# An mLSTM and pooling encoder block on eight cores: the depthwise convolution in 32x32 tiles, and three orders changed

### What is the reference?

```python
h = rms_norm(x, norm_pre_g)
u_a, z_a, q, k, v, o, z_b, gates, g_a, g_b = split(h @ w_in)
y_a = pool_mix(multiscale_pool(u_a)) * silu(z_a)
# depthwise, 5 taps over time, 1024 channels of q and 1024 of k
qk = silu(centred_depthwise_conv(concat([q, k]), conv_qk_w, conv_qk_b))
q, k = split(qk)                       # 4 heads of 256
h_fwd = mlstm_direction(q, k, v, i_pre[0], f_pre[0])   # chunks of 128 tokens
h_bwd = flip(mlstm_direction(flip(q), flip(k), flip(v), ...))
hb = rms(h_fwd + h_bwd) * mlstm_norm_g
y_b = hb * sigmoid(o) * silu(z_b)
out = (sigmoid(g_a) * (y_a @ Wa) + sigmoid(g_b) * (y_b @ Wb)) @ w_out
return x + rms_norm(out, norm_post_g)
```

### Which lines change?

The convolution works in 32x32 tiles: one C item covers all four channel blocks (lanes: two of k, two of q) over 512 tokens, with 5 x 16 matmuls into four banks. A head so has 16 Q and 4 C items, in new orders and new places; `pass2` holds items of the head after next. The pre-convolution tiles of q and k are separate, and the host rolls channels so that the rotated tiles meet again. ScalarE gives each of the four lanes' banks back with an increment of its own, and takes the later lanes in later steps. In a forward step the output gate's product stands ahead of the numerators, its two activations ahead of `tmp`; VectorE weighs the next scores right behind the state, and multiplies the gate at the step's end. At the start, x is loaded through 8 buffers for 4, the constants come in pieces, and more items stand under the loading; the weight loads are put at other places.

```diff
...
+    def q4(g):
+        return [("Q", ci, g) for ci in (2, 3, 0, 1)]
+
+    def conv(g):
+        return [("C", 0, g)]
+
+    def needs(g):
+        return sorted({g, min(g + 1, NG - 1), max(g - 1, 0)})
+
+    order_x = q4(0) + q4(1) + conv(0) + q4(2) + conv(1) + q4(3) + conv(2) + conv(3)
+    order_o = [("Q", ci, g) for a in (0, 2) for c0 in (2, 0) for g in (a, a + 1) for ci in (c0, c0 + 1)] + [u for g in range(NG - 1, -1, -1) for u in conv(g)]
+    order_b = q4(3) + q4(2) + conv(3) + q4(1) + conv(2) + q4(0) + conv(1) + conv(0)
+    order_f = q4(3) + q4(2) + q4(1)[:2] + conv(3) + q4(1)[2:] + conv(2) + q4(0) + conv(1) + conv(0)
+    BACK_ALL = (0, 1, 2, 3, 3, 4, 4, 5, 6, 6, 7, 7, 8, 9, 9, 10, 10, 11, 12, 14)
+    BACK = (0, 1, 2, 3, 4, 6, 6, 7, 8, 9, 11, 14)
+    AHEAD = 2 * NG
+    U_AHEAD, U_BACK = 8, 14
+    U_FWD = (4, 5, 6, 7, 9, 10, 11, 12, 14, 15)
+    UNDER = {4: 1, 5: 1, 6: 1, 7: 1, 8: 1, 9: 1, 10: 1, 11: 1, 12: 2, 13: 1, 14: 1, 15: 2}
+    def order_of(H):
+        return order_x if H == 0 else (order_o, order_b, order_f, order_f)[H % NH]
 
     def item_of(H, k):
-        return (items0 if H % NH == 0 else items)[k]
+        return order_of(H)[k]
...
-    V_AT = {t: 3 + t // 2 for t in range(NT)}
-    U_AT = {3: 1, 4: 1, 5: 1, 6: 2, 7: 1, 8: 2, 9: 1, 10: 2, 11: 2, 12: 2, 13: 2, 14: 2, 15: 2, 16: 3}
-    G_AT = NT // 2 + 3
...
+    def back_items(P, i):
+        if P % NH == 0:
+            return [k for k in range(NI) if BACK_ALL[k] == i]
+        if P % NH < NH - 1:
+            return [AHEAD + j for j in range(NI - AHEAD) if BACK[j] == i]
+        return []
...
+    def ahead_items(P, t):
+        return [t // 2] if P % NH < NH - 2 and t % 2 == 1 else []
+
...
-        RINGS = {"under": (ps_u0, ps_u1), "first": (ps_u0, ps_u1, ps_b, ps_nc), "out": (ps_u0, ps_u1),
-                 "end": (ps_u0, ps_u1, ps_nb, ps_nc), "back": (ps_u0, ps_u1, ps_nb, ps_nc), "ahead": (ps_u0, ps_u1)}
+        RINGS = {"begin": (ps_u0, ps_u1, ps_na, ps_nb), "out": (ps_u0, ps_u1), "late": (ps_u0, ps_u1, ps_s, ps_p),
+                 "end": (ps_nb, ps_nc, ps_b, ps_na), "back": (ps_u0, ps_u1, ps_nb, ps_nc), "ahead": (ps_u0, ps_u1)}
...
+        N_LANES = {"Q": 1, "C": 4}
+        under_slots = [t for t in sorted(UNDER) for _ in range(UNDER[t])]
+
+        def lane_places(H, k):
+            c = item_of(H, k)[0] == "C"
+            if H == 0 and k >= K0:
+                return [("first", 0, k)] * (4 if c else 1)
+            if H == 0:
+                t = under_slots[k]
+                late = ("x", 0, t + 1) if t + 1 < NT else ("first", 0, K0)
+                return [("x", 0, t)] * 2 + [late] * 2 if c else [("x", 0, t)]
+            if H % NH == 0:
+                t, sq = out_slots[k], H // NH - 1
+                late = ("o", sq, t if out_slots[min(k + 1, NI - 1)] == t else t + 1)
+                return [("o", sq, t)] * 2 + [late] * 2 if c else [("o", sq, t)]
+            if H % NH > 1 and k < AHEAD:
+                return [("f", H - 2, 2 * k + 1)]
+            i = BACK_ALL[k] if H % NH == 1 else BACK[k - AHEAD]
+            return [("b", H - 1, min(i + d, NT - 1)) for d in ((0, 0, 1, 2) if c else (0,))]
...
+        LANES = ((2, 0, 0), (3, 1, 1), (0, 2, 2), (1, 3, 3))
...
-                        for oh in range(2):
-                            for ih in range(2):
-                                rows, s = slice(ih * 64, ih * 64 + 64), (oh + ih) % 2
-                                ins = e.matmul(banks[ih][oh * 64:oh * 64 + 64, :], diag[rows, ci + s, j, :], qkpre[rows, s, col],
+                        for ci, bk, turn in LANES:
+                            for r in range(4):
+                                rows, o = slice(r * 32, r * 32 + 32), (r + turn) % 4 * 32
+                                ins = e.matmul(banks[bk][o:o + 32, :], diag[rows, ci, j, :], qk_pre[ci][rows, col],
                                                start=(j == 0), stop=(j == 4))
                 ins.then_inc(p_un, 1)
...
-                    if t == 0:
-                        out_gate(sq, h, t)
+                    out_gate(sq, h, t)
...
-                    if t > 0:
-                        out_gate(sq, h, t)
-                    if h + 1 < NH:
-                        if NT + t in in_step:
-                            item(H + 1, in_step[NT + t])
-                    else:
-                        u_unit(sq, NT + t)
+                    for k in ahead_items(h, t):
+                        item(H + 2, k)
+                    for j in u_step(h, NT + t):
+                        u_unit(sq, j)
...
+            def items_at(place):
+                for H, k, lane in lane_lists.get(place, []):
+                    kind, ci, g = item_of(H, k)
+                    n = H * NI + k
+                    e.wait_ge(p_un, n + 1)
+                    if kind == "Q":
+                        e.copy(qk_pre[ci][:, 2 + g * 512:2 + (g + 1) * 512], item_banks[n][0]).then_inc(a_un, 1)
+                    else:
+                        cl, bk, _ = LANES[lane]
+                        cg = (0 if cl < 2 else 8) + (H % NH) * 2 + cl % 2
+                        act(qkt[H % 2][:, cl, g * 512:(g + 1) * 512], item_banks[n][bk], AF.Silu, bias=par[:, P_CB + cg:P_CB + cg + 1]).then_inc(a_un, 1)
...
+                    e.wait_ge(p_b, n_b(sq, h, True, t) + 1)
+                    e.wait_ge(v_g, n)
+                    act(tgs[:, 0, :], ps_b[:, 0:256], AF.Tanh, scale=0.5)
+                    act(tgs[:, 1, :], ps_b[:, 256:512], AF.Silu).then_inc(a_b, 1)
                     e.wait_ge(v_rr, n + 1)
                     if n >= 2:
                         e.wait_ge(v_h, n - 1)
                     act(tmp[:, t % 2, :], ps_nb[:, 0:256], AF.Identity, scale=rr[:, t % 2, 1 - t % 2, :]).then_inc(a_tmp, 1)
-                    e.wait_ge(p_b, n_b(sq, h, True, t) + 1)
-                    e.wait_ge(v_g, n)
-                    act(tgs[:, 0, :], ps_b[:, 0:256], AF.Tanh, scale=0.5)
-                    act(tgs[:, 1, :], ps_b[:, 256:512], AF.Silu).then_inc(a_b, 1)
-                    if h + 1 < NH:
-                        if NT + t in in_step:
-                            item(H + 1, in_step[NT + t])
-                    else:
-                        u_evac(sq, NT + t)
+                    items_at(("f", H, t))
...
                     if t < NT - 1:
                         state(H, True, t)
+                        weigh(H, t + 1)
                     e.wait_ge(p_num, n + 1)
                     den = ps_n.rearrange("p (a b) -> p a b", a=3)[:, k2:k2 + 2, 256:257]
                     at = [GC * 2 * NH * NT + h * NT + t, (GC * 2 + 1) * NH * NT + h * NT + NT - 1 - t, (GC * 2 + 2) * NH * NT + h * NT + t]
                     a, b = at[k2:k2 + 2]
                     clv = gx.rearrange("p g h t -> p (g h t)")[:, a:b + 1:b - a].unsqueeze(2)
                     e.scalar_tensor_tensor(dd[:, k2], den, -1.0, clv, ALU.mult, ALU.max).then_inc(v_da, 1)
-                    if t > 0:
-                        gate(H, t - 1)
                     e.wait_ge(v_da, n + 1)
                     e.tensor_tensor(dd[:, k2], dd[:, k2], den, ALU.max).then_inc(v_db, 1)
                     e.wait_ge(v_db, n + 1)
                     e.reciprocal(rr[:, k2], dd[:, k2]).then_inc(v_rr, 1)
-                    if t < NT - 1:
-                        weigh(H, t + 1)
                     y_tile(H, t)
                     if t + 2 < NT - 1:
                         k_scale(H, True, t + 2)
@@ -1287,6 +1349,7 @@
                         e.wait_ge(v_y, n - 5)
                         e.wait_ge(a_hs, n - 5)
                     e.scalar_tensor_tensor(hst[:, t % 6, :], ps_nf[k2][:, 0:256], rr[:, k2, k2, :], tmp[:, k2, :], ALU.mult, ALU.add).then_inc(v_h, 1)
+                    gate(H, t)
...
-                n = sq * NT + t
-                if n >= 4:
-                    e.wait_ge(v_xn, n - 3)
-                e.dma_start(out=xin[:, t % 4, :], in_=x_d[sq, t * 128:(t + 1) * 128, :]).then_inc(x_ld[t % 4], 16)
+                if t >= 8:
+                    e.wait_ge(v_xn, t - 7)
+                e.dma_start(out=xin_at(t), in_=x_d[sq, t * 128:(t + 1) * 128, :]).then_inc(x_ld[t % 8], 16)
...
-                    e.dma_start(out=cst[:, 0:512], in_=cst_d[:, 0:512]).then_inc(c_in[0], 16)
+                    e.dma_start(out=cst[:, 0:128], in_=cst_d[:, 0:128]).then_inc(c_in[0], 16)
+                if t == 5:
+                    e.dma_start(out=cst[:, 128:512], in_=cst_d[:, 128:512]).then_inc(c_in[5], 16)
...
```

More of the change, by code:

```diff
@@ L108, in build @@
     y_d = dt("y", [NSEQ, S, D], F32, "ExternalOutput")
[L111 to L125, removed]
@@ L138, in n_item, with last_q @@
     def n_item(H, u):
-        return H * NI + item_at[0 if H % NH == 0 else 1][u]
-    V_AT = {t: 3 + t // 2 for t in range(NT)}
-    U_AT = {3: 1, 4: 1, 5: 1, 6: 2, 7: 1, 8: 2, 9: 1, 10: 2, 11: 2, 12: 2, 13: 2, 14: 2, 15: 2, 16: 3}
-    G_AT = NT // 2 + 3
[L145 to L148, removed]
+        return H * NI + order_of(H).index(u)
+    def last_q(H, half):
```

(107 more changed lines are left out.)

193 lines of the change are left out of this document (101 added, 92 removed).

### What does the profiler show before the change?

The page is one execution under the profiler, slowest core; times in us unless marked ns, Lnnn a source line. Parts: engine busy times, 40 slices in busy tenths (PEclk is TensorE's granted clock), DMA queues, the critical chain, the costliest instruction groups (busy, mean ns, idle before and its releaser), DMA issues.

```text
span 1724.3 us, 33884 instructions; the slowest of 8 cores (1713.6 to 1725.3 us)
## 1 busy us (share of the span) xinstructions
PE 1630.8 (95%) x10166; PEld 862.5 (50%) x10354; DVE 801.4 (46%) x2078; ACT 748.3 (43%) x1649; POOL 370.6 (21%) x589
## 2 busy tenths in 40 slices
PE   4889999999999999999988899999999999999998
PEld 3445555555555444444443455555565554444443
DVE  4336748475464322222434584664736542111246
ACT  4665555645443233333344555555554421111123
POOL 3202203031131123332111030221302211222221
PEclk9999999999999999999999999999999999999998
DMA  7932322224021534343963322241230160212247
GB/s 193 187 78 49 70 39 44 38 57 81 14 38 25 110 80 88 97 91 81 259 200 99 65 41 45 43 70 21 61 58 13 34 99 4 49 28 46 41 159 240
DMA packets 121006, 135.25 MB, mean 78 GB/s; under 512 B 91136, under 2 KB 99456, under 8 KB 116608
## 3 DMA queue, kind: packets, MB, share of 16 engines
q0 software_dynamic: 9504, 53.22, 17.7%
q1 hardware_dynamic: 111328, 79.86, 17.3%
HBM read 142.22 MB, written 23.07 MB: 96 GB/s over the span
## 4 chain that ended last, share of the span: by engine, by line
PE 91%; issue 3%; DMA 2%; ACT 2%; DVE 1%; DVEq 0%; POOL 0%; SPq 0%; ACTq 0%; POOLq 0%
PE ps_b L495 26%; PE ps_u L495 26%; PE ps_n L495 19%; PE ps_p L495 8%; PE ps_s L495 7%; PE ps_u L562 4%; DMA xT<-x_ch 1%; ACT qkt L847 1%; DMA xin<-x 1%; DMA cst<-consts 1%; PE ps_n L762 1%; PE ps_n L512 0%; ACT qkpre L882 0%; ACT L847 0%; DVE sp L1221 0%
## 5 line engine op out<-in xcount | busy, mean ns | idle before, releaser
L495 PE MATMUL ps_b<-wog,xT 128*128 128x512 bf16 x972 | 233.0, 379 | 3.2
L1196 DVE SCALAR_TENSOR_TENSOR cst<-cst,gx,ps_p 128x512 f32<-128x512 f32 x168 | 125.3, 746 | 169.8 <-PE ps_p L495 169.2
L1442 POOL TENSOR_SCALAR cbf<-cst,gx 128x512 bf16<-128x512 f32 x120 | 98.2, 818 | 279.9 <-DVE cst L1196 276.7
L1490 POOL TENSOR_TENSOR mgT<-tA,tB 128x512 bf16<-128x512 f32 x64 | 80.9, 1264 | 342.0 <-DVE tB L1323 342.0
L495 PEld LDWEIGHTS ps_b<-wog,xT 128*128 128x128 bf16 x1024 | 99.2, 98 | 95.8 <-issue 1.7
L495 PE MATMUL ps_u<-xT,wqk 128*128 128x512 bf16 x505 | 124.7, 387 | 13.5 <-ACT qkt L847 11.0
L847 ACT ACTIVATE tmp<-ps_n,rr 128x256 f32<-128x256 f32 x128 | 60.6, 473 | 146.4 <-DVE rr L1278 146.4
L495 PE MATMUL ps_n<-xT,wqk 128*128 128x512 bf16 x459 | 109.8, 379 | 1.5
L495 PE MATMUL ps_b<-wv,xT 128*128 128x256 bf16 x768 | 99.5, 273 | 0.0
L847 ACT ACTIVATE tgs<-ps_b 128x256 f32<-128x256 f32 x256 | 84.2, 381 | 29.2 <-PE ps_b L495 26.2
L847 ACT ACTIVATE qkt<-ps_u,par 128x512 bf16<-128x512 f32 x118 | 74.7, 684 | 39.0 <-PE ps_u L562 37.5
(11 more groups left out here) (264 smaller groups left out, 2995.4 us busy)
## 6 DMA issues: line engine op xcount, KB each, us to landing
xin<-x SPq DMA_DIRECT2D x32, 512.0 KB, 4.6
w<-w POOLq DMA_DIRECT2D x16, 1024.0 KB, 10.6
ybT<-x SPq DMA_DIRECT2D x32, 512.0 KB, 6.6
wog<-w_og POOLq DMA_DIRECT2D x8, 1024.0 KB, 10.4
y<-yo SPq DMA_DIRECT2D x16, 512.0 KB, 4.2
y<-ybT SPq DMA_DIRECT2D x15, 512.0 KB, 4.0
wv<-w_v POOLq DMA_DIRECT2D x8, 544.0 KB, 6.1
wqk<-w_k POOLq DMA_DIRECT2D x8, 512.0 KB, 7.0
```

The lines of the kernel that those rows point to most:

```text
L495: ins = e.matmul(out, l, r, start=(i == 0), stop=(i == n - 1))
L1196: e.scalar_tensor_tensor(cst32[:, n % 2, :, :], cst32[:, (n - 1) % 2, :, :], gxs(GK, 0 if fwd else 1, H % NH, i), src, ALU.mult, ALU.add). ...
L1442: e.tensor_scalar(cbf[:, (t + 1) % 2, :, 0:256], cst32[:, m % 2, :, :], gxs(GS, 0, h, t + 1), 1.0, ALU.mult, ALU.mult).then_inc(g_cf, 1)
L1490: e.tensor_tensor(mgT[:, oc, g * 512:(g + 1) * 512], tA[:, k, :], tB[:, k, :], ALU.add).then_inc(g_mg, 1)
```

### What were the times without the change?

| What | Value |
|---|---|
| Time, median of 3 | 1723.79 us (1722.25 to 1724.28) |
| Profiled execution, its own time | 1726.96 us |
| Span of its slowest core | 1725.3 us (other cores 1713.6 to 1724.3) |
| Mean granted TensorE clock of the cores | 0.986 to 0.994 |
| TensorE matmul busy | 1630.8 us, 95% |
| TensorE weight loads busy | 862.5 us, 50% |
| VectorE, ScalarE, GpSimd busy | 46%, 43%, 21% |
| Chain that ended last | PE 91%, issue 3%, DMA 2%, ACT 2%, DVE 1% |
| Idle time of PE before the first x tiles (ps_b, DVE xn) | 17.0 us in 3 waits |
| Idle time of PE behind ACT's silus (qkt) | 11.7 + 5.5 us |

### Faster or slower?

Run time stayed within half a per cent, up by 0.3%.

The changed kernel took 1730.87 us in the median of 12 executions, the one before 1723.84 us (12 executions beside them). The ratio is 1.003, with a 95% interval of 1.0019 to 1.0041: 0.3%, or 5 us, slower. Executions in which the cores of one die ran at a lower granted clock (5 of the 12 of the changed kernel) count in the medians, but no ratio uses them. Forecast were 1681 us.

A forecast was written before the change was run, and what follows sets the result against it. The prediction took TensorE to bound the kernel (busy 95% of the span). Its terms, tiles, new waits, forward order and start, summed as 1724 - 39 + 5 - 3 - 6 = 1681 us, range 1660 to 1708.

The forecast's parts named there:

- TensorE bounds the kernel, and a C item costs 1.48 us: Whole kernel before: TensorE busy 95% of the span, 91% of the chain of waits; a conv item costs 1.48 us.
- Sixteen small tiles run in the time of four, 1.75 us an item at most, 39 us saved: Convolution on TensorE: 64 items, 95 us, become 32 of about 1.75 us, 56 us in all; 39 us saved.
- The rival, small matmuls start no faster than every 60 ns: Convolution: at 60 ns a start an item takes 5.1 us, kernel near 1785 us; slower by over 0.2% given 0.08.
- A C item leaves four silus to ScalarE, 2.7 us: ScalarE after a conv: four banks, 2.7 us, against about 1.5 us of TensorE, mostly covered; 5 us of new waits.
- Forward passes: the gate product ahead of the numerators hides the wait for the weighed scores: Forward steps: gate product moved ahead hides that wait; VectorE's work stays; about 3 us gained.
- The start, 6 us: Kernel start, TensorE idle 21 of 82 us: more items move under the loading of x, loads no smaller; 6 us gained.

### Why was the prediction wrong?

**The main cause.** The kernel did not get faster because the work saved on TensorE came out as TensorE waiting: in the complete traces its busy time fell by 34 us and its idle time rose by 32 us. The largest part lies in the backward passes of head 0. The item orders put all 20 items of head 1 (16 Q, 4 C) into the 16 steps of head 0's backward pass, for 16 items before, and a C item now fills all four free banks, which one in-order ScalarE gives back with four silus of 0.69 us over three steps. These passes went from 35.5 to 56.3 us and from 30.3 to 49.2 us: +39.7 us, for 13 us more TensorE work. In the two passes together TensorE waited 22.1 us, for 1.7 before: 17.5 us for silus and 4.6 for ScalarE's copies. The mean granted clock fell from 1.00 to 0.96 and 0.95, which costs some 4.5 us (an estimate from these clocks and the lengths of the passes). The waits and the clock make up nearly all of the 27 us that these passes lose beyond their work.

With only the steps of the items changed, so that a C item shares its step with no other item, the kernel took 1720.95 us, 9 us less than the changed one; the two passes took 51.6 and 42.5 us, 3.0 and 5.0 us less once it is counted that one Q item of each now runs ahead of it. With half of the lanes given to VectorE (without their silu) the passes took 51.8 and 44.0 us, the kernel 1720.32 us. Both runs remove only part of the 27 us; that the rest is the same kind of wait is read from the trace (among them a silu behind a table load of 1.28 us, and the clock at its lower level behind that wait), and no run removed it.

Point by point:

- *TensorE bounds the kernel, and a C item costs 1.48 us:* right for before, where a backward pass of 41.5 us had 41.5 us of TensorE busy. In the changed kernel the time no longer followed TensorE's work alone.
- *Sixteen small tiles run in the time of four, 1.75 us an item at most, 39 us saved:* right as TensorE work, and cautious: an item takes 1.4 to 1.48 us, and by such prices the items lost 49 us. With the 64x64 tiles alone put back into the new schedule the kernel took 1754.41 us, 26 us more, of some 34 us of added TensorE work. The trace shows a round of 16 small matmuls every 0.22 us. The Trainium skill, "TensorE: Matmul & The Clock Gate", Part 3 on packing, says that 16 tiles of 32x32 overlap with some 4 ns for each further tile; the trace agrees in that starting 16 matmuls every 0.22 us did not slow the item.
- *The rival, small matmuls start no faster than every 60 ns, and the kernel ends near 1785 us:* did not happen (0.22 us / 16 = 14 ns a start). The terms of the prediction give 1788 us for it, not 1785.
- *A C item leaves four silus to ScalarE, 2.7 us; "other step work covers most of that. I take 5 us of new waits off the gain":* **this step failed.** TensorE's idle time rose by 32 us, and the stages lost about 55 us against the work of their items: 27 in the backward passes of head 0, 21 in those of heads 1 and 2, 9 in the last forward passes. Silus were priced as throughput (2.7 us beside 1.5 us), with ScalarE busy 43%; but the wait comes from position. A Q item behind a C item waited 0.95 to 2.2 us for the first silu, one two steps later 1.8 us for the fourth lane's. With all four lanes taken in the item's own step, head 0's backward passes became 3.7 and 3.2 us shorter, but elsewhere TensorE waited up to 2.3 us for the next step's copy of the value product, the clock fell to 0.96 in four other passes, and the kernel was 12 us slower. The Trainium skill, "TensorEngine Tiling (Array Packing)", section PSUM Bottleneck, warns that tiling speeds up TensorE and not the copies out of PSUM; the trace agrees in that the silus still take 687 to 695 ns each, and now end what TensorE waits for.
- *Not counted at all: steps left empty.* In the backward passes of heads 1 and 2, 12 items stand where 16 stood. An item had covered the copy of the value product; in an empty step TensorE waits 0.58 us or more for it, 2.9 us a pass. Four passes lost 7 us of work each and became 0.9 to 2.1 us shorter. When four Q items (6.9 us) were put back into each of them, they grew by only 3.8 to 5.0 us.
- *Forward passes: the gate product ahead of the numerators hides the wait for the weighed scores, "about 3 us":* right in kind, too small in size. TensorE's waits for these scores fell from 9.9 to 0.3 us, and with the old order alone put back the kernel took 1742.8 us, 14 us more. But a forward pass has a second limit beside TensorE. In a run of steps without an item the second and later ones take 3.3 to 3.8 us each, VectorE's round with its wait for `tmp`, for 2.84 us of TensorE work. With four Q items of 1.72 us taken out of each of four forward passes these shortened by only 0.8 to 2.2 us (two of them by an estimated 2 to 3 us, had the clock stayed at its upper level), while the backward passes that took them in grew by 3.8 to 5.0 us, and the kernel took 1739.83 us. So up to one item in every second forward step is nearly free, and items in backward steps are not. In sum the change took items out of the last forward passes (16 to 10, which gave back 12 us for 21 us of work; four of the six empty steps stand in a row) and put more into head 0's backward passes.
- *The start, 6 us:* the start became 6.3 us shorter and the first output projection 6.2 us, but that is what their convolutions save (4 C items of 1.43 for 8 of 1.48 us, 6 us each), which the predicted 39 us held already; beyond it nothing came, and TensorE's waits for the normalised x stayed at 21 us (21.6 before).

The balance, if such effects may be added: the tiles gained 26 us and the forward order 14 us, and 5 us were lost in the end, so the rest of the change (item orders, places, four-bank items) cost about 45 us. Of this, 9 us came back by other steps for the items in the backward passes. How the rest is shared between the four banks and the places stays open.

### What carries over to other kernels?

When a faster operation needs more banks at once, price its drain: how long until the first bank is back, what stands ahead of the last one in the draining engine's order, and which item asks for it next. Lay out the work that fills gaps by pass, not by sum: find the step time that a pass keeps when fillers are taken out (3.3 to 3.8 us here, for 2.84 us of TensorE work), because a filler below it is nearly free and one above it costs in full. And a step that loses its filler can show a latency (0.58 us here) that was always there.

### What was not expected of the hardware?

- Sixteen 32x32 tiles with sixteen weight loads a round, each row group reading four different moving operands in turn, kept pace with rounds of four 64x64 tiles: 80 matmuls start within 1.1 us, a round every 0.22 us.
- One pause of 2.23 us at TensorE, behind a ScalarE table load of 1.28 us, was followed by a granted clock of 0.57 over 3.2 us; the next item took 3.01 for 1.72 us, so this wait cost 1.3 us on top of itself. Two pauses of 1.80 us later in the same pass were not followed by a lower clock, and no run took the table load away.
